# Sample state sums as one product over 64 rows, with keys and values put into padding tokens

### What does this kernel compute?

```
def _wkv7_step(S, inp):
    r_t, d_t, k_t, v_t, a_t, b_t = inp
    sa = jnp.einsum('bhij,bhj->bhi', S, a_t)
    S = S * d_t[:, :, None, :] + sa[..., None] * b_t[:, :, None, :] + v_t[..., None] * k_t[:, :, None, :]
    y = jnp.einsum('bhij,bhj->bhi', S, r_t)
    return S, y
```

### What does the change do?

`Vm` is gone. The 32 padding tokens of the last chunk now hold, in `bt`, the samples' `kt`, and in `z`, the samples' values once more. The transposes to token order then give 64 rows of which the lower half belongs to the keys, `Usam` gets the values in its lower half, and `sample_state` makes one product over 64 rows. GpSimd copies the values, ScalarE the keys (after `prep`); the last chunk's products wait for that copy.

```diff
+            pool.wait_ge(S["z_done"], 4)
+            tell("pool_i", g.tensor_copy(z[:, 8:12, TOK:TW], z[:, 8:12, SEQ:TOK]), False)
             pool.wait_ge(S["exps"], 1)
...
             def chunk(n):
+                if n == NC - 1:
+                    pe.wait_ge(S["prep"], 2)
...
-                for w, src in enumerate((bt, kt)):
+                for w, src in enumerate((bt, kt) if n < NC - 1 else (bt,)):
                     for c in range(CT):
                         for o in H:
                             last = mm(ps[o, b, w * 256 + c * CH:w * 256 + (c + 1) * CH], src[o, c, n * CH:(n + 1) * CH], ident[o, o])
...
                 take(b)
-                for i in range(2):
-                    for h, o in enumerate(H):
-                        l, r = ((QB(LAST)[R[h], c, CH:], Um), (QK[R[h], LAST, c, 2 * CH:], Vm))[i]
-                        last = mm(ps[o, b, :], l, r[R[h], c, :, :].rearrange("p b i -> p (b i)"), i == 0, i == 1)
+                for o in H:
+                    last = mm(ps[o, b, :], QB(LAST)[o, c, CH:], Um[o, c, :, :].rearrange("p b i -> p (b i)"))
                 last.then_inc(S["sd_ps"], 1)
...
+            act.wait_ge(S["prep"], 1)
+            copy(bt[:, :, TOK:TW], kt[:, :, SEQ:TOK]).then_inc(S["prep"], 1)
             for m in range(6):
                 mem_key(m)
...
-                copy(QB(n)[:, :, CH:], src[:, 0, :, :])
-                tell("tok_out", copy(QK[:, n, :, 2 * CH:], src[:, 1, :, :]), False)
+                last = copy(QB(n)[:, :, CH:], src[:, 0, :, :])
+                if n < NC - 1:
+                    last = copy(QK[:, n, :, 2 * CH:], src[:, 1, :, :])
+                tell("tok_out", last, False)
...
             updates(1)
-            spread(Vm, lambda c: Vtok[:, NC - 1, c, :])
+            for h in range(2):
+                beside = slice(CH * h + 32, CH * h + 64)
+                last = v.tensor_copy(Usam[beside], Vtok[beside, NC - 1, :, :])
+            tell("um_ready", last, False)
             state(1)
...
             dve.wait_ge(S["smp_ps"], 3)
-            tell("smp_out", v.tensor_copy(Usam.rearrange("p c i -> p (c i)"), ps[:, 7, 0:256]))
+            dve.wait_ge(S["um_ready"], 1)
+            for h in range(2):
+                rows = slice(CH * h, CH * h + 32)
+                last = v.tensor_copy(Usam[rows].rearrange("p c i -> p (c i)"), ps[rows, 7, 0:256])
+            tell("smp_out", last)
             spread(Um, lambda c: Usam[:, c, :])
```

More of the change, by code:

```diff
@@ L294, in build @@
         Um = part(scratch, 2560, CT, NB, CH)
-        Vm = part(scratch, 10240, CT, NB, CH)
         Wf = part(scratch, 2560, CT, NB, CH)
```

### What does the profiler show before the change?

One profiled execution on the slowest core, in us unless ns is written; L12 is line 12 of the kernel. 1 busy time (PEld: TensorE's weight loads), 2 busy tenths in 40 slices (PEclk: granted clock), 3 DMA queues, 4 the chain that ended last, 5 costly groups with the idle time before them and its releaser, 6 DMA issues.

```text
span 1311.2 us, 18800 instructions
## 1 busy us (share of the span) xinstructions
PE 1272.4 (97%) x8194; PEld 626.8 (48%) x8194; DVE 412.3 (31%) x835; ACT 192.2 (15%) x353; POOL 16.7 (1%) x38
## 2 busy tenths in 40 slices
PE   9999999999999999999999999999999999999996
PEld 7777866677773443434433343433433343433432
DVE  4987746433122122131222113122121212122122
ACT  4015323222121010000100000010100000010102
POOL 0002000000000000000000000000000000000000
PEclk9999999999999999999999999999999999999999
DMA  9325041495989999999999999999999999999994
GB/s 314 134 100 140 7 142 63 167 378 225 413 303 419 428 426 428 428 427 427 429 428 434 431 431 431 431 431 431 430 432 432 432 432 432 432 432 430 424 426 184
DMA packets 33956, 464.41 MB, mean 354 GB/s; under 512 B 7825, under 2 KB 9425, under 8 KB 13025
## 3 DMA queue, kind: packets, MB, share of 16 engines
q1 hardware_dynamic: 33056, 459.53, 84.1%
q0 software_dynamic: 832, 3.90, 0.8%
HBM read 458.34 MB, written 5.07 MB: 353 GB/s over the span
## 4 chain that ended last, share of the span: by engine, by line
PE 75%; DMA 21%; DVE 2%; ACT 1%; issue 0%; SPq 0%; DVEq 0%
PE ps L1174 38%; PE ps L612 25%; DMA ring<-in_w_down 9%; DMA arena<-in_w_down 7%; DMA ring<-in_w_gate 5%; PE ps L1205 4%; PE ps L1250 3%; PE ps L1187 1%; PE ps L1201 1%; PE ps L1193 1%; DVE ring L1583 0%; DMA ring<-in_w_in 0%; PE ps L1295 0%; PE ps L1238 0%; PE ps L1252 0%; DVE arena L1586 0%
## 5 line engine op out<-in xcount | busy, mean ns | idle before, releaser
L1174 PE MATMUL ps<-ring,xT 128*64 128x512 f32 x1536 | 343.2, 598 | 4.4 <-DMA ring<-in_w_gate 3.9
L612 PE MATMUL ps<-arena,ring 128*128 128x288 f32 (+3 forms) x1136 | 228.3, 368 | 2.3 <-DMA ring<-in_w_in 2.2
L1174 PEld LDWEIGHTS ps<-ring,xT 128*64 128x64 f32 x1536 | 106.4, 137 | 231.0 <-issue 221.6
L612 PEld LDWEIGHTS ps<-arena,ring 128*128 128x128 f32 (+1 forms) x1136 | 177.4, 177 | 48.3 <-issue 4.2
L1174 PE MATMUL ps<-ring,arena 128*64 128x512 f32 x768 | 173.3, 601 | 7.5 <-DMA ring<-in_w_down 7.5
L1338 ACT ACTIVATE arena<-ps 128x512 f32<-128x512 f32 (+5 forms) x136 | 76.3, 569 | 630.1 <-PE ps L1193 364.7
L1174 PE MATMUL ps<-arena,xT 128*64 128x512 f32 x512 | 114.7, 595 | 0.0
L1174 PEld LDWEIGHTS ps<-ring,arena 128*64 128x64 f32 x768 | 53.4, 138 | 109.4 <-issue 98.0
L2043 DVE TENSOR_TENSOR arena<-arena,ps 128x512 f32<-128x512 f32 x64 | 44.0, 688 | 130.2 <-PE ps L1250 117.3
L1995 DVE TENSOR_TENSOR xT<-ps,vec 128x1024 f32<-128x1024 f32 x15 | 18.4, 1225 | 175.3 <-PE ps L1205 175.3
L1174 PEld LDWEIGHTS ps<-arena,xT 128*64 128x64 f32 x512 | 35.4, 137 | 71.1 <-issue 68.3
(11 more groups left out here) (222 smaller groups left out, 789.3 us busy)
## 6 DMA issues: line engine op xcount, KB each, us to landing
ring<-in_w_up SPq DMA_DIRECT2D x18, 4096.0 KB, 29.5
ring<-in_w_up SPq DMA_DIRECT2D x28, 2048.0 KB, 22.9
ring<-in_w_down SPq DMA_DIRECT2D x14, 4096.0 KB, 30.3
ring<-in_w_gate SPq DMA_DIRECT2D x9, 4096.0 KB, 30.1
arena<-in_w_gate SPq DMA_DIRECT2D x9, 4096.0 KB, 30.0
ring<-in_w_down SPq DMA_DIRECT2D x16, 2048.0 KB, 21.5
ring<-in_w_gate SPq DMA_DIRECT2D x14, 2048.0 KB, 22.7
arena<-in_w_gate SPq DMA_DIRECT2D x14, 2048.0 KB, 26.8
```

What stands on the lines that cost most here:

```text
L612: return nc.tensor.matmul(out, lhsT, rhs, start=start, stop=stop)
L1174: last = nc.tensor.matmul(out[AT[h ^ swap], :], lhs(k), part(weights(i), 0, 4, D)[:, k % 4, h * 512:(h + 1) * 512], start=(fresh and k == ...
```

### How long did it take before?

| what | before |
|---|---|
| time, median of 3 runs | 1311.62 us (1309.96 to 1312.79) |
| profiled execution, its own time | 1312.96 us |
| its span | 1311.2 us |
| TensorE matmul (PE) busy | 1272.4 us, 97% |
| VectorE (DVE) busy | 412.3 us, 31% |
| ScalarE (ACT) busy | 192.2 us, 15% |
| chain that ended last | PE 75%, DMA 21%, DVE 2%, ACT 1% |

### What did the forecast say?

The prediction took TensorE to set the pace where the change acts. It summed 7.7 late start + 1.0 clock - 4.2 saved + 0.2 extra copy = 4.7 us slower: 1316.4 us, range 1313.6 to 1319.4.

### Faster or slower?

The edit hardly moved the run time (+0.35%).

The changed kernel took 1316.49 us (median of 5 runs, 1315.42 to 1317.32) against 1311.62 us before (1309.31 to 1312.97): ratio 1.0035, 95% interval 1.0023 to 1.0046, so 3.0 to 6.0 us slower. Its profiled execution took 1315.42 us, with a span of 1313.6 us.

The account below looks back on a forecast made before the run.

Parts of the forecast that it names:

- The key copies are held back by a copy that waits ahead of them: ScalarE's program: key copies, before at 117.59 us, cannot start until "prep" is told, at about 126.8 us.
- The first chunk starts 7.7 us late by displaced work: Key product on TensorE: last four of ten pieces, 7.0 us, move behind "prep"; first chunk near 137.0, not 129.25 us.
- 1 us more by a slow clock: TensorE before the last four key pieces: idle some 8.5 us, so a slow start costs 1 us.
- The shorter state sums (3.8 us): Sample states on TensorE: one of two products per channel tile goes, a 1.02 us row four times, saving some 3.8 us.
- the shorter last transposes (0.4 us): Last transposes to token order on TensorE: they lose half, saving some 0.4 us.
- an extra copy: VectorE: one more small copy, adding 0.2 us.
- The argument that TensorE is busy nearly all the time here: Sample states: TensorE, busy 26.79 of 27 us, sets the pace, so work taken off or added counts in full.
- The shift reaches the end: Expert stage: it begins with slots that TensorE frees, so the 4.7 us shift should reach the end.
- The strongest way to the other side: Expert stage: weight transfers, 21% of last chain, set the end; loss and gain vanish, 1311.6 us; chance of same time 0.13.

### Why was the prediction right, and what in it was not?

The main cause: the new ScalarE copy, which waits for the scaled keys, was put ahead of the six copies of memory key products, which have no need of the scaled keys and free the banks that later key products use. TensorE stood still for 8.5 us and then did the last four of ten pieces of that product in the way of the first chunk, which started 9.07 us late. With the order of the two exchanged and all else of the change kept, the kernel took 1308.04 us, and with the wait alone added to the kernel before, 1322.01 us, beside 1312.38 us for the kernel before; the change itself took 1316.49 us beside 1311.62 us.

- The key copies are held back by a copy that waits ahead of them: right, and shown from both sides by those two kernels. The Trainium skill ("PSUM — Partial Sum Buffer", section "Engine vs sequencer instructions") says that ScalarE's queue is strictly first in, first out; the trace agrees: the key copies started at 124.37 us, after the padding copy at 124.16 us, though the products that they copy had ended by 116.34 us.
- The first chunk starts 7.7 us late by displaced work, and 1 us more by a slow clock: it was 9.07 us in the trace of the change. With TensorE kept busy during the stand by products on constants, the clock stayed at 1.00 and the delay was 7.59 us; so displaced work and its short wait are 7.6, the clock 1.5. The clock's term was taken from the start of the kernel before and came out 0.5 us small. The Trainium skill ("TensorE: Matmul & The Clock Gate", section "What's actually happening") says that the array's clock is halved when it is idle and released by activity; the trace agrees, from 1.00 to 0.50 during the stand and back to 1.00 during the work after it.
- The shorter state sums (3.8 us) and the shorter last transposes (0.4 us) save 4.2 us, less 0.2 for an extra copy: this is the term that was mis-sized. The sample states took 2.57 us less, not 3.8, in the change as with the order exchanged. Three of the four products saved 0.85 us each, a little under the 0.95 that was put in. The saving of the first turned into a wait, 0.86 us longer than before, for ScalarE's square (1.07 us against 0.21). The last transposes saved about what was forecast (50 records in 1.62 us, before 66 in 2.09), so the gain is some 3.1 us. Between the first chunk and the end of the sample states the kernels with the shorter sums gained 2.16 us (the change), 2.98 (order exchanged) and 3.57 (TensorE kept busy); what spreads them is a stretch that the change doesn't touch, told in the last section. The argument that TensorE is busy nearly all the time here (26.79 of 27 us), so that what is taken off it counts in full, failed at that place: the missing 0.21 us were this very wait, and ScalarE, with two table loads ahead of the square, was the later one there already. The timed gain with the order exchanged, 2.5 to 5.6 us, can't decide between 3.1 and the forecast, so this rests on the traces.
- The shift reaches the end: yes, in the main. From the end of the sample states to the end of the span the five traces have 1060.0 to 1062.5 us, and the kernel with the longest delay, the one with the wait alone, has the longest stretch. The change's own trace is at 1060.0, 1.8 us under that of the kernel before; whether that is scatter or a small part taken back, one trace each doesn't show. From the key pieces on its front was 6.91 us late (9.07 less 2.16) and the end of its span 5.1, and the timed loss is 3.0 to 6.0 us. The two spans differ by only 2.4 us, since the profiled execution of the kernel before reached the key pieces 2.7 us later.
- The forecast of 1316.4 us met 1316.49 more closely than its terms deserve: that is luck. A loss 0.4 us too small (8.7 against 9.07) and a gain some 0.9 to 1.8 us too large (4.0 against 3.1, or 2.16 in the change's own trace) should have put the time 1.3 to 2.2 us later; differences of that size between executions, such as the 1.8 us of the last stretch, hid it.
- The strongest way to the other side, that the expert weights' transfers set the end and swallow the shift, did not happen: the wait alone made the kernel 8.0 to 13.0 us slower.

### What carries over to other kernels?

Before a new instruction with a wait goes into an engine's program, look at what stands behind it there: copies that free banks must not queue behind a wait that comes later than their own. Place the new one behind them; here that order alone was worth some 8 us (1316.49 beside 1311.62 for the kernel before, against 1308.04 beside 1312.38) and turned a loss into a gain of 2.5 to 5.6 us. When work is taken off a saturated engine, look for the next place where it waits, however briefly (here 0.21 us): what is saved ahead of it can come back there as waiting, here 0.86 us.

### What was not expected of the hardware?

The price of a stand of nearly equal length differed: in the change, after 8.53 us, the four pieces took 8.63 us; with the wait alone, after 8.33 us, they took 10.19 us, since the clock was back at 1.00 by 128 us in one trace and only by 132 us in the other. At 1.00 they took 7.14 us.

In the two kernels whose TensorE had stood still, some 21.5 us after the first chunk a gap of 1 us came up that waits for nothing which the profile shows. After the change, and in the kernel before with the wait alone, TensorE's timeline:

```profile
157.16 0.33 PE L613 MATMUL ps<-ring 64*64 64x64 f32 x2 [1.15 <-issue]
```

```profile
158.53 0.70 PE L612 MATMUL ps<-ring 64*64 64x64 f32 x17 [0.88 <-issue]
```

With the order exchanged it was 0.24 us; in the kernel before and with TensorE kept busy it is missing. The 80 records around it took 1.83 us (kept busy), 2.32 (before), 2.38 (order exchanged), 3.07 (wait alone) and 3.23 (the change). This difference of 0.85 us between the change and the order-exchanged kernel accounts for that between their 117.99 and 117.17 us from the first chunk to the end of the sample states. In nearly the same order a 16 KB packet of the instruction queue (q8 in the page's list of DMA queues) starts later: some 2.1, 0.9, 0.4 and 0.4 us ahead of the first of these records, and in the change 0.4 us behind it. That TensorE waited there for its own instructions would fit these five traces, but no run tried it.
